# The low part of a weight unit written over its raw slot

### What does this kernel compute?

```python
def decoder_layer(x, mk, mv, ..., lw):
    mix, ... = mix_block(rms_norm(x, norm_mix), w_in, ..., w_out, ...)   # z = hn @ w_in (2048 x 5128); out = [A|B|C|D] @ w_out (2048 x 2048)
    x = x + mix
    x = x + cross_attend(rms_norm(x, norm_cross), mk, mv, w_q, w_o)      # w_q 2048 x 512, w_o 512 x 2048
    ffn, ffn_st = conv_ffn(rms_norm(x, norm_ffn), w_up, w_fconv, w_down, ffn_prefix)
    return x + ffn, ...

def mem_kv(mem, g, w_kv):
    k, v = jnp.split(rms_norm(mem, g) @ w_kv, 2, axis=-1)                # w_kv 2048 x 1024
    ...

def conv_ffn(hn, w_up, w_fconv, w_down, prefix):
    up = hn @ w_up                                                       # 2048 x 11008
    up_c, state = causal_dwconv(up, prefix, w_fconv)
    g, u = jnp.split(up_c, 2, axis=-1)
    return (jax.nn.silu(g) * u) @ w_down, state                          # 5504 x 2048
```

### What was edited?

A low part is written over the raw slot that it comes from and is read there by TensorE. The five buffers `w_lo` go; the room makes 11 raw slots of their own in place of 7 and 6 high buffers in place of 5 (17 buffers of 4 KB in each partition both ways). A slot is now loaded again when TensorE is done with the unit (`used`), not when VectorE is. The high part still has its own buffer, the splits now go as far as unit u + 6, and `U_EARLY` is one unit earlier; `U_MORE` stays at the same units. The operations on each engine, their shapes and the units are the same. The two gate units keep their low part in the high buffer.

```diff
--- before.py
+++ after.py
@@ -61,7 +61,7 @@
 
 
 UNIT = 1024
-RAW, SP = 7, 5
+RAW, SP = 11, 6
 
 U_GATE = [0, 3]
 U_KV = [(1, 4), (2, 5)] + [(n, n + 1) for n in range(6, 18, 2)]
@@ -121,8 +121,8 @@
 S_EARLY, S_MORE, S_LATE = RAW, RAW + EARLY, RAW + EARLY + MORE
 N_SLOTS = S_LATE + LATE
 KV_SLOTS = [S_LATE, S_LATE + 1]
-U_EARLY = U_KV[-1][1] + 1 + SP + RAW + len(KV_SLOTS)
-U_MORE = [U_MV + 4 * _q + SP + RAW + EARLY - 1 for _q in range(MORE // 2)]
+U_EARLY = U_KV[-1][1] + 1 + RAW + len(KV_SLOTS)
+U_MORE = [U_MV + 4 * _q + RAW + EARLY for _q in range(MORE // 2)]
 U_MORE = [_n + (2 if _q > 1 else 0) for _q, _n in enumerate(U_MORE)]
 U_KEYS = U_MORE[0] + 2
 U_LATE = U_MORE[-1] + 7
@@ -234,12 +234,16 @@
         early_raw = at("early_raw", 0, [P, EARLY, UNIT])
         keep = Place(at, 4 * HB, end)
         w_raw = keep.take("w_raw", [P, RAW, UNIT])
+        lows = [at(f"low{n}", keep.last + n * UNIT * 4, [P, UNIT], F32R) for n in range(RAW)]
+        lows += [at(f"low_early{n}", n * UNIT * 4, [P, UNIT], F32R) for n in range(EARLY)]
+        lows += [at(f"low_more{n}", 2 * HB + n * UNIT * 4, [P, UNIT], F32R) for n in range(MORE)]
         w_hi = keep.take("w_hi", [P, SP, UNIT], F32R)
-        w_lo = keep.take("w_lo", [P, SP, UNIT], F32R)
         cst = keep.take("cst", [P, N_CST])
         vec = keep.take("vec", [P, N_VEC])
         mk_t = keep.take("mk_t", [P, H, NM])
+        lows.append(at("low_mk_t", keep.last, [P, UNIT], F32R))
         mv_t = keep.take("mv_t", [P, MT, GW])
+        lows.append(at("low_mv_t", keep.last, [P, UNIT], F32R))
         R_B = keep.pos
         x_raw = at("x_raw", R_B, [P, KD, T])
         mix = Place(at, R_B, end)
@@ -330,11 +334,14 @@
         old = Place(at, R_VTOK, R_DT)
         c_lo = old.take("c_lo", [P, KD, NQ], F32R)
         kc = old.take("kc", [P, H, NM])
+        lows.append(at("low_kc", old.last, [P, UNIT], F32R))
         fn_bc = at("fn_bc", old.last, [NQ, D])
         vc = old.take("vc", [P, MT, GW])
+        lows.append(at("low_vc", old.last, [P, UNIT], F32R))
         sqm_tmp = old.take("sqm_tmp", [P, 4, NM])
         prob = at("prob", old.last, [NPQ, H, NM])
         prob_raw = at("prob_raw", old.last, [P, UNIT])
+        lows.append(at("low_prob", old.last, [P, UNIT], F32R))
         sqm_sum = old.take("sqm_sum", [P, NM])
         rs_m = old.take("rs_m", [P, NM])
         ss = old.take("ss", [NQ, 3, 4])
@@ -463,6 +470,9 @@
         def raw_of(n):
             return raw_tiles[SLOT[n]][:, 0:WIDTH.get(n, UNIT)]
 
+        def low_of(n):
+            return lows[SLOT[n]][:, 0:WIDTH.get(n, UNIT)]
+
         block = ctx.enter_context(nc.Block())
 
 
@@ -479,7 +489,7 @@
             for n in range(UNITS_AFTER[-1][-1] + 1, N_UNITS):
                 if PREV[n] >= 0:
 
-                    sp.wait_ge(lo_ready, PREV[n] + 1)
+                    sp.wait_ge(used, PREV[n] + 1)
                 elif n == U_EARLY:
 
                     sp.wait_ge(used, U_KV[-1][1] + 1)
@@ -616,7 +626,7 @@
                     pool.wait_ge(conv_done, 2 * c + k + 1)
                 if c == NG - 2:
 
-                    pool.wait_ge(lo_ready, FN_LAST + 1)
+                    pool.wait_ge(used, FN_LAST + 1)
                     pool.dma_start(fn_bc[:, :], ins["final_norm"].partition_broadcast(NQ)).then_inc(fn_in, 16)
                 if c:
 
@@ -931,7 +941,7 @@
         @block.tensor
         def _(pe):
             def parts(n):
-                return w_hi[:, n % SP, :], w_lo[:, n % SP, :]
+                return w_hi[:, n % SP, :], low_of(n)
 
             def still_block(n, b, views, hi, lo, k, first, last):
 
@@ -1359,7 +1369,7 @@
                         h = blocks(w_hi[:, n % SP, :], P)
                         tt(h[:, :, GC:P], blocks(raw_of(n), GC), h[:, :, 0:GC], ALU.subtract).then_inc(lo_ready, 1)
                     else:
-                        tt(w_lo[:, n % SP, 0:w], raw_of(n), w_hi[:, n % SP, 0:w], ALU.subtract).then_inc(lo_ready, 1)
+                        tt(low_of(n), raw_of(n), w_hi[:, n % SP, 0:w], ALU.subtract).then_inc(lo_ready, 1)
                     at_unit[0] += 1
 
             def past(u):
```

### Where does the old version spend its time?

How to read it: one execution, slowest core, us unless ns; L and a number is a source line. 1 busy time by engine, 2 the same in 40 slices (tenths; PEclk the granted TensorE clock), 3 DMA queues, 4 the chain that set the end, 5 groups by cost and what they waited for, 6 DMA issues and landing times.

```text
span 781.5 us, 10432 instructions; the slowest of 8 cores (772.5 to 781.5 us)
## 1 busy us (share of the span) xinstructions
PE 739.6 (95%) x3861; PEld 518.7 (66%) x3861; DVE 634.9 (81%) x662; ACT 527.0 (67%) x651; POOL 291.4 (37%) x255
## 2 busy tenths in 40 slices
PE   4899999999999879999999899999999999999975
PEld 3899998675676437977656566655666666656643
DVE  3978335849967799676499899989999999989876
ACT  4944133558747787465498687877888887877675
POOL 1000001100401340100018777493957759483841
PEclk9999999999999999999799999999999999999999
DMA  8963225999999998998899999999999999999992
GB/s 243 328 219 89 80 88 169 217 305 329 327 309 326 339 296 286 319 284 276 285 317 344 316 344 323 336 339 317 341 323 335 327 336 337 327 341 312 313 343 88
DMA packets 62330, 224.12 MB, mean 287 GB/s; under 512 B 7547, under 2 KB 7625, under 8 KB 61744
## 3 DMA queue, kind: packets, MB, share of 16 engines
q1 hardware_dynamic: 59920, 216.91, 85.9%
q0 software_dynamic: 2208, 6.48, 2.9%
q10 hardware_dynamic: 152, 0.07, 0.0%
HBM read 221.95 MB, written 1.48 MB: 286 GB/s over the span
## 4 chain that ended last, share of the span: by engine, by line
PE 71%; DMA 11%; DVE 9%; ACT 3%; POOL 3%; issue 2%; SPq 0%; POOLq 0%; ACTq 0%; DVEq 0%
PE ps L959 39%; PE ps L941 14%; PE ps L1316 11%; DVE w_lo L1362 7%; DMA w_raw<-in_wall 5%; ACT w_hi L657 2%; DMA early_raw<-in_wall 2%; DMA more_raw<-in_wall 2%; PE ps L972 2%; DVE m_lo L1655 1%; DMA x_tok<-in_x_tok 1%; PE ps L983 1%; PE ps L1277 1%; POOL st_out L608 1%; PE ps L1105 0%
## 5 line engine op out<-in xcount | busy, mean ns | idle before, releaser
L1362 DVE TENSOR_TENSOR w_lo<-w_raw,w_hi 128x1024 fp32r<-128x1024 f32 (+1 forms) x136 | 178.7, 1345 | 58.0 <-ACT w_hi L657 57.1
L657 ACT ACTIVATE w_hi<-w_raw 128x1024 fp32r<-128x1024 f32 (+2 forms) x138 | 143.0, 1047 | 93.4 <-PE ps L941 42.3
L1362 DVE TENSOR_TENSOR w_lo<-early_raw,w_hi 128x1024 fp32r<-128x1024 f32 (+1 forms) x136 | 173.3, 1310 | 24.1 <-ACT w_hi L657 19.7
L657 ACT ACTIVATE w_hi<-early_raw 128x1024 fp32r<-128x1024 f32 (+1 forms) x136 | 140.4, 1047 | 42.4 <-PE ps L959 31.4
L959 PE MATMUL ps<-w_hi,c_hi 128*74 128x512 f32 (+1 forms) x368 | 145.2, 395 | 4.4 <-DVE w_lo L1362 3.5
L959 PE MATMUL ps<-w_hi,c_lo 128*74 128x512 f32 (+1 forms) x368 | 143.5, 390 | 0.0
L959 PE MATMUL ps<-w_lo,c_hi 128*74 128x512 f32 (+1 forms) x368 | 143.2, 389 | 0.0
L1362 DVE TENSOR_TENSOR w_lo<-more_raw,w_hi 128x1024 fp32r<-128x1024 f32 (+1 forms) x77 | 108.0, 1433 | 4.4 <-ACT w_hi L657 3.7
L657 ACT ACTIVATE w_hi<-more_raw 128x1024 fp32r<-128x1024 f32 (+1 forms) x77 | 79.2, 1037 | 18.4 <-PE ps L959 11.0
L959 PE MATMUL ps<-w_hi,a_all 128*74 128x512 f32 (+4 forms) x288 | 91.0, 397 | 0.5 <-DVE w_lo L1362 0.5
L941 PE MATMUL ps<-a_all,w_hi 128*128 128x260 f32 x512 | 84.0, 287 | 1.4 <-DVE w_lo L1362 1.4
(11 more groups left out here) (341 smaller groups left out, 1207.1 us busy)
## 6 DMA issues: line engine op xcount, KB each, us to landing
w_raw<-in_wall SPq DMA_DIRECT2D x134, 512.0 KB, 15.4
early_raw<-in_wall SPq DMA_DIRECT2D x130, 512.0 KB, 17.1
more_raw<-in_wall SPq DMA_DIRECT2D x70, 512.0 KB, 18.1
mk_t<-in_wall SPq DMA_DIRECT2D x16, 512.0 KB, 17.2
mv_t<-in_wall SPq DMA_DIRECT2D x16, 512.0 KB, 17.6
prob_raw<-in_wall SPq DMA_DIRECT2D x9, 512.0 KB, 18.3
kc<-in_wall SPq DMA_DIRECT2D x8, 512.0 KB, 17.5
vc<-in_wall SPq DMA_DIRECT2D x7, 512.0 KB, 17.9
```

The costliest lines, as they stand in the source:

```text
L657: nc.scalar.activation(dst, src, ACT.Copy).then_inc(hi_ready, 1)
L1362: tt(w_lo[:, n % SP, 0:w], raw_of(n), w_hi[:, n % SP, 0:w], ALU.subtract).then_inc(lo_ready, 1)
```

### What were the times without the change?

| | before |
|---|---|
| time, median of 3 | 788.22 us |
| the profiled execution: its own time | 783.34 us |
| its span | 781.5 us |
| TensorE (PE) busy | 739.6 us, 95% |
| VectorE (DVE) busy | 634.9 us, 81% |
| ScalarE (ACT) busy | 527.0 us, 67% |
| GpSimd (POOL) busy | 291.4 us, 37% |
| DMA | 224.12 MB, mean 287 GB/s |
| chain that ended last | PE 71%, DMA 11%, DVE 9%, ACT 3%, POOL 3%, issue 2% |
| SyncE waiting to issue a unit (L472) on w_lo of DVE | 497.2 us, 323 times |
| ScalarE waiting to write w_hi (L657) on PE | 90.7 us and 54.8 us |

### Did it help?

The kernel needs nearly the same time, 0.47% more.

The changed kernel took 788.38 us against 784.8 us, medians of 21 runs each; the ratio is 1.0047, 95% interval 1.0036 to 1.0058. It is slower, by 3.6 us by the medians and 3.7 us by the ratio. (In some executions the cores of one half of the chip run at a lowered TensorE clock and take some per cent longer; the ratios leave these out, and the medians do not.) The profiled execution's slowest core has a span of 785.2 us; before it was 781.5 us.

What follows compares the result with a forecast made beforehand. The prediction took the loads to set the end, by when they were last held up and their lead then. Its terms, -0.9 - 2.3 - 1.4 + 1.6 = -3.0 us, led from 788.2 to about 785 us, range 779 to 791.

Steps and rivals of the forecast that it cites:

- one more high buffer saves TensorE about 1.4 us: Feed-forward: when VectorE blocks, one more high buffer saves TensorE one unit, about 1.4 us.
- the end to be set by the loads: Feed-forward: the loads' lead shrinks about 0.18 us a unit, used up near the end; when loads were last held up decides.
- The idle DMA time forecast to go: Between about 280 and 390 us: with VectorE's lag out of SyncE's wait, idle 0.9 and 2.3 us should mostly go.
- where nothing was to change: At 350 us: 4.0 us of idle DMA belong to waits for TensorE at the joins and stay.
- One unit less of lead: Loads ahead of the feed-forward: with VectorE on time the lead falls from 33 units to 32, about 1.6 us lost.
- The rival that was named: Feed-forward: 262 subtractions each some 0.13 us longer, VectorE sets the pace, near 810 us; slower by over 2%: 0.05.

### Why was the prediction wrong?

The forecast was 3 us faster, and the kernel was 3.7 us slower by the ratio (788.38 against 784.8 us, ratio 1.0047, interval 1.0036 to 1.0058). That the time lies within the forecast range of 779 to 791 us is no support for the reasoning: it started from 788.2 us, a median of three runs, and the direction was wrong.

**The main cause: the sixth high buffer lets VectorE fall two units behind ScalarE in place of one, and then GpSimd's first copy of a chunk waits about 9.6 us for a gap in VectorE's work.** With 5 high buffers and all else of the change kept, the kernel ran at 0.9998 (0.9983 to 1.0012) of the kernel before. With 6 high buffers in the old scheme, nothing written in place and two raw slots less, it ran at 1.0085 (1.006 to 1.011), part of it from the missing raw slots, and had the same slow copies (mean 4.01 us, before the change 1.59, in the changed kernel 4.03). With all buffers of the change and one wait that makes VectorE stand still until the copy is done, the four cores of one chip whose clock was lowered least took 782.1 us in the mean, against 785.4 us for the change and 783.35 us before. And in one execution of the changed kernel itself, a core on which VectorE lagged by one unit ran 452 matmuls in 100 us of the feed-forward, where a core with two units of lag ran 422 at the same clock.

**How one buffer does this.** A chunk of the feed-forward is 24 units. While GpSimd works on the chunk's convolutions, VectorE's subtractions take 1.6 to 1.8 us, more than TensorE's 1.39 us a unit (four in 5.56 us), so VectorE falls behind, by as much as the high buffers allow. Alone it starts one every 1.14 us. From the two rates, an estimate, one unit of lag takes 1 / (1/1.14 - 1/1.39) = 6.3 us to make up, and until then VectorE has no gap. The next chunk's first copy arrived with one unit of lag before and with two after; it took 1.4 us and 9.6 us in chunk 4. The extra 8 us delay the convolution, ScalarE's Silu, the function that comes next, waits (41.2 us in all, before 8.4 us), no high parts are made for about 4.5 us, and TensorE loses some 2 us in a chunk: 36.04 us in place of 34.16.

**The Trainium skill bears on this.** The page "SBUF — State Buffer", section "SBUF: two separate sides", states that VectorE and GpSimd share one pair of ports as an exclusive lock, that a VectorE operation with two inputs in SBUF, the memory that holds these tiles, takes it against a GpSimd operation that reads SBUF, and that the other then "fully blocks". The trace agrees: the subtraction has two SBUF inputs, and the copy of 8 columns, which takes 0.19 us at its shortest, took 9.6 us under it. Here the copy stayed blocked over eight subtractions in a row, until a gap. The runs show the wait for a gap; that the port is its reason rests on the page.

**The step that failed.** It was the term that one more high buffer saves TensorE about 1.4 us when VectorE blocks. The sign was wrong: the buffer was counted as a store of finished work, but in this stage it held a high part that VectorE had not come to, and the longer lag cost some 2 us in each of six chunks. The profile before had the signs: VectorE was busy for 288 of 300 us from 400 to 700 us, the same copy's mean was 1.59 us with a shortest of 0.19 us, and GpSimd had part of the last chain near 412 to 434 us. The forecast also took the end to be set by the loads, and in the changed kernel it no longer was: landings fell from 11% to 2% of the chain that ended last, and GpSimd rose from 3% to 14%. The price of the lag is larger than the 3.7 us of the result. From chunk 2 to chunk 9 the slowest cores, in one profiled execution each, took 241.3 us before and 251.9 us after, 10.6 us more. The changed kernel had reached chunk 2 2.4 us earlier, and from chunk 9 to the end it took 62.9 us in place of 67.4, 4.5 us less: there TensorE had starved for loads, and now it did not, since slower chunks use up the lead more slowly. 10.6 - 2.4 - 4.5 = 3.7 us, the difference of the two spans.

**The step that held in part.** Freeing a slot at TensorE's use took VectorE's lag out of the wait of the loads. The idle DMA time forecast to go was 0.9 us near 280 us and 2.3 us near 380 us. Near 380 us only 0.4 us went, but between 280 and 310 us 3.2 us did: the forecast had counted one slice there and left out two, in which the DMA share before was 0.84 and 0.91. From 340 to 360 us, where nothing was to change, the mean share stayed, 0.84 and 0.82. The sum, 3.6 us, is near the forecast 3.2 us; no run shows that it shortened the kernel by as much.

**The lead.** One unit less of lead was priced at 1.6 us. A twelfth raw slot with five high buffers ran at 0.9982 (0.9959 to 1.0006), against 0.9998 with eleven, 1.3 us; the size agrees, but the intervals overlap. With five high buffers the whole slot scheme nets to nothing measurable (between 1.3 us faster and 1 us slower by the interval), where the forecast's terms for it, -0.9, -2.3 and +1.6 us, make -1.6 us, just outside that. Which of them was off stays open.

**The rival that was named did not come.** Subtracting in place was feared to lengthen each subtraction by a tenth. The mean of one on the kernel's own raw slots was 1.345 us before and 1.301 us after, and without GpSimd beside it one still starts every 1.14 us, in both kernels.

### What carries over to other kernels?

A deeper buffer between two engines is room for a lag as well as for a lead. Where an engine is near its limit and another engine's short instruction was seen to wait for a gap in its work, count how long it runs without one before deepening its queue. If it must stay deep, a wait placed where the other engine's first instruction comes can cost less than it gives, and a gain on TensorE's pace is worth only what the loads leave of it.

### What did the runs show of the hardware that had not been expected?

A GpSimd copy that takes 0.19 us at its shortest lasted 9.6 to 12.6 us on the slowest core, over eight or more VectorE subtractions in a row; the one followed here ended in the first gap between two of them, of 0.09 us. Where VectorE was made to wait for it, it took 0.19 to 0.80 us. Adding that wait to VectorE, which was busy for most of the stage, made the four cores that could be compared faster, 782.1 us in place of 785.4.

A lowered TensorE clock hid the fault. On a core with a clock of 0.856 the changed kernel's first copies took at most 0.94 us in chunks 2 to 9, and the changed kernel, the one with the wait and the kernel before took 835.42, 835.53 and 836.07 us: timed only there, they would have shown no difference. In the execution in which core 0 ran at 0.82 until 550 us, VectorE stayed at most one unit behind for about four chunks after the clock had come back.
